# Carrying a norm's square sum across a layer boundary, tile by tile, in a two-layer diffusion backbone

## The chip, the cores and the metric

One core of a Trainium2 chip runs the whole program: 256 context and 256 latent tokens, model width 1024, two layers. The metric is the device time of one execution in microseconds (us). The engines are TensorE (PE) for matrix products, VectorE (DVE), ScalarE (ACT) and GpSimd (POOL) for elementwise work, and SyncE (SP), whose queue issues most loads from HBM.

## The reference, cut to what matters

Each layer is a token-mixing part (an input projection `z`, four branches, gates, an output projection `w_o`) and a gated feed-forward part (`up`, a three-tap convolution, a gate, `down`). Around both stand norms, modulated by vectors that come from the condition:

```
def rmsnorm(x, g):
    y = x * rsqrt(mean(x * x, axis=-1) + NORM_EPS)
    return y * g
def modulate(h, shift, scale):
    return h * (1 + scale) + shift
```

At the boundary of the layers this is computed, with y the result of `down` in layer 0:

```
x = x + gate0 * rmsnorm(y, norm_ffn_post[0])
h = modulate(rmsnorm(x, norm_mix_pre[1]), shift1, scale1)
z = h @ w_in[1]
```

shift, scale and gate are slices of `silu(c) @ ada_w + ada_b`, a product with one row for context and one for latent tokens.

## The kernel before, in words

**Layout.** Channels lie on the 128 partitions, tokens in the free dimension. The stream X is eight tiles of 128 channels by 512 tokens. Layer 1 computes only the 256 latent columns where the context is no longer needed, so its tiles of `z` have 256 or 512 columns.

**Split products.** PE multiplies in a reduced form of float32. Weights and activations are split into a high part (`whi`, and index 0 of HR, H2, UA, UB; a copy on ACT) and a low part (`wlo`, index 1; a subtraction on DVE), and each 128x128 block takes three products: hi·hi, hi·lo, lo·hi. `project` (L2182) does this for one output tile; `project_first` (L2200) does it for several tiles abreast, k by k for the first five k (`ABREAST`), so that PE can start while the activations are still being split; then each tile's last three k in turn.

**Weights.** SP loads 1 MB blocks into a ring of three slots (`RING`). A slot is loaded again when both its halves have been split, or, for modulation blocks, when PE has used it. `split_until(n)` (L990 on ACT, L1512 on DVE) splits the next halves in a fixed order into `SPLIT` = 3 buffers that turn, with nine in all where `extra` gives more room (`half_plan`, L355).

**The order of the work** is written out by hand. `job_list` (L217) numbers all jobs of PE; each engine's program repeats the order, and waits are on semaphore counts that follow from these numbers. `bank_plan` gives each job one of eight PSUM banks in turn.

**Modulation blocks.** `fill_plan` (L176) spreads 48 products `mod` (each 1 MB of ada_w, 16 short products with 32 rows of the array) and their transpositions `modt` over places where PE would wait. `before` lists the places for layer 0's later blocks and layer 1's first eight, `after` those for layer 1's others. In `before` three of them stand at the end of layer 0 (`("end", 0, 0)`), and the first of `after` stands in layer 1's first norm (`("gap", 1, 0)`). The norm of layer 1 needs all of its first eight.

**The boundary of the layers.** For each tile of `down`, ACT writes its square and a copy F; DVE adds the squares of six tiles. PE's product with a matrix of ones (L2172, in `sum_squares`) sums over the channels, ACT takes the root as Ln and Exp (`norm_root`, L983 and L986), and DVE's `residual` (L1573, its operations L1579 and L1585) scales F and adds it to X. Then ACT squares the eight tiles of X into YB, PE sums them (again L2172), and three weight halves of layer 1's input projection are split (L1006, L1519) ahead of ACT's second root. `norm_apply` (L1552) on DVE and `norm_finish` (L1023) on ACT make the input: X times the root (L1571, into Z), shift and gain (L1035), high part (L1041), low part (L1558, into HR). DVE's low part trails by two tiles. In `norm_finish` ACT's order is

```
for i in range(KT + 1):
    if i < KT:
        act.wait_ge(h_half, 8 * no + i + 1)
        ...
    if i:
        act.wait_ge(h_full, 8 * no + i)
        act.activation(dst[:, 0, i - 1, c0:c1], src[:, i - 1, c0:c1], ACT.Copy).then_inc(h_hi, 1)
```

so that the high part of tile i - 1 comes behind shift and gain of tile i. `project_first` then begins with the three tiles 12, 13 (256 columns) and 14 (512 columns) of `z`.

**A fusion that is there already.** Between layer 0's `wo` and `up` (`FUSED` = (0,)) the square sum of the new X isn't taken from X. With o the tile of `wo` and r its root, sum((x + r·a·o)²) is sum(x²) + 2r·sum(x·a·o) + r²·sum((a·o)²). The three sums and that of o² are gathered per tile while the next tile is projected (ACT L1411 to L1422, DVE L2030 to L2044), PE sums each over the channels (L2616 to L2624), DVE combines them (L2051 to L2058), and ACT takes the second root (L1432, L1433). Then DVE goes tile by tile: scale L2064, add to X L2069, norm L2073, low part L2077; ACT does shift and gain (L1441) and, right behind it, the high part (L1445).

## Time and profile before

| | |
|---|---|
| median of 2 runs | 1672.07 us (1670.36 to 1673.78) |
| the profiled execution | 1662.92 us |
| its span, first to last instruction | 1661.1 us |
| mean granted TensorE clock | 0.979 |
| busy: PE, DVE, ACT, POOL | 96%, 56%, 48%, 19% |

The profile is of one execution. Its times count from the first instruction. Busy shares are of the span; PE's matmuls are pipelined and their ends are modelled, so the start of one to the start of the next is the better measure of pace. The granted clock is 1.00 at 2.4 GHz and 0.50 at 1.2 GHz.

### The profile page before, as it was taken

The numbers are of one execution on the slowest core, as the hardware profiler recorded it, in microseconds if no ns is written. First come the engines' busy times: TensorE is split into PE (matmuls) and PEld (weight loads), VectorE is DVE, ScalarE is ACT, GpSimd is POOL, SyncE is SP. The second block draws the span as 40 slices with busy tenths as digits, with TensorE's granted clock in tenths as the row PEclk, the third lists the DMA queues.
The fourth block names the chain that finished last, engine by engine and source line by source line (L and its number), as shares of the span: only waits on it lengthen the run. The fifth ranks groups of instructions, "written<-read, shape, count | busy, mean of one in ns | idle before, by whom it ended". The sixth has DMA issues, their size and how long they took to land.

```text
span 1661.1 us, 33301 instructions
## 1 busy us (share of the span) xinstructions
PE 1586.9 (96%) x14192; PEld 1325.4 (80%) x14192; DVE 926.4 (56%) x1473; ACT 793.1 (48%) x1311; POOL 313.2 (19%) x256
## 2 busy tenths in 40 slices
PE   6999999999999999999999998999988899999997
PEld 3788767767778886888888885987777789799997
DVE  3273455565465478655553226645766365577754
ACT  4332456473454366434343226425765354566652
POOL 0160235322110000211222000402433120012201
PEclk8999999998999999999999999999999999999999
DMA  9752334223853261333226343933413394635463
GB/s 335 185 170 82 114 109 155 79 93 98 269 206 102 89 215 51 102 102 101 83 71 113 102 133 102 285 102 123 151 38 129 109 311 142 226 130 178 166 179 113
DMA packets 230738, 234.43 MB, mean 141 GB/s; under 512 B 6144, under 2 KB 217472, under 8 KB 230592
## 3 DMA queue, kind: packets, MB, share of 16 engines
q1 hardware_dynamic: 210720, 190.09, 35.0%
q0 software_dynamic: 15264, 35.92, 7.8%
q10 hardware_dynamic: 4608, 6.29, 1.1%
q8 instruction: 114, 1.87, 0.4%
q14 instruction: 32, 0.26, 0.0%
HBM read 216.55 MB, written 15.73 MB: 140 GB/s over the span
## 4 chain that ended last, share of the span: by engine, by line
PE 69%; DVE 4%; ACT 2%; issue 2%; DMA 2%; POOL 0%; ACTq 0%; DVEq 0%
PE ps L2191 16%; PE ps L2192 16%; PE ps L2193 16%; PE ps L2592 2%; PE ps L2426 2%; PE ps L2438 1%; PE ps L2238 1%; PE ps L2478 1%; PE ps L2214 1%; PE ps L2215 1%; PE ps L2216 1%; PE ps L2585 1%; PE ps L2587 1%; PE ps L2586 1%; PE ps L2400 1%
## 5 line engine op out<-in xcount | busy, mean ns | idle before, releaser
L1006 ACT ACTIVATE whi<-ring 128x1024 fp32r<-128x1024 f32 (+1 forms) x264 | 274.9, 1045 | 492.3 <-PE ps L2193 445.8
L1519 DVE TENSOR_TENSOR wlo<-ring,whi 128x1024 fp32r<-128x1024 f32 (+1 forms) x264 | 326.5, 1241 | 182.6 <-ACT whi L1006 181.9
L2191 PE MATMUL ps<-H,whi 128*128 128x256 f32 (+1 forms) x640 | 214.4, 335 | 1.8 <-DVE wlo L1519 1.8
L2192 PE MATMUL ps<-H,whi 128*128 128x256 f32 (+1 forms) x640 | 214.2, 335 | 0.0
L2193 PE MATMUL ps<-H,wlo 128*128 128x256 f32 (+1 forms) x640 | 214.2, 335 | 0.0
L2191 PE MATMUL ps<-HR,whi 128*128 128x512 f32 (+1 forms) x568 | 202.8, 357 | 0.5 <-DVE wlo L1519 0.3
L2193 PE MATMUL ps<-HR,wlo 128*128 128x512 f32 (+1 forms) x568 | 199.0, 350 | 0.0
L2192 PE MATMUL ps<-HR,whi 128*128 128x512 f32 (+1 forms) x568 | 198.9, 350 | 0.0
L2191 PEld LDWEIGHTS ps<-H,whi 128*128 128x128 f32 x640 | 121.5, 190 | 14.4 <-issue 1.9
L2193 PEld LDWEIGHTS ps<-H,wlo 128*128 128x128 f32 x640 | 121.5, 190 | 12.2
L2192 PEld LDWEIGHTS ps<-H,whi 128*128 128x128 f32 x640 | 121.5, 190 | 12.0
L2191 PEld LDWEIGHTS ps<-HR,whi 128*128 128x128 f32 x568 | 108.2, 190 | 18.1 <-issue 3.8
L2192 PEld LDWEIGHTS ps<-HR,whi 128*128 128x128 f32 x568 | 108.3, 191 | 14.1 <-issue 0.7
L2193 PEld LDWEIGHTS ps<-HR,wlo 128*128 128x128 f32 x568 | 108.2, 191 | 14.0
L898 POOL TENSOR_SCALAR pr<-pr,stat 128x512 f32<-128x512 f32 (+1 forms) x48 | 74.7, 1567 | 231.9 <-DVE stat L1791 231.9
L2191 PE MATMUL ps<-UA,whi 128*128 128x512 f32 (+1 forms) x320 | 107.7, 337 | 0.3 <-DVE wlo L1519 0.3
L2193 PE MATMUL ps<-UA,wlo 128*128 128x512 f32 (+1 forms) x320 | 107.5, 336 | 0.0
L2192 PE MATMUL ps<-UA,whi 128*128 128x512 f32 (+1 forms) x320 | 107.5, 336 | 0.0
L960 POOL TENSOR_TENSOR CU<-CU,rs 128x512 f32<-128x512 f32 (+1 forms) x22 | 39.3, 1786 | 294.5 <-ACT rs L1487 294.5
L2191 PE MATMUL ps<-HG,whi 128*128 128x512 f32 (+1 forms) x256 | 87.9, 343 | 1.2 <-DVE YB L1934 1.0
L2193 PE MATMUL ps<-HG,wlo 128*128 128x512 f32 (+1 forms) x256 | 86.0, 336 | 0.0
L2192 PE MATMUL ps<-HG,whi 128*128 128x512 f32 (+1 forms) x256 | 86.0, 336 | 0.0
(361 smaller groups left out, 3138.8 us busy)
## 6 DMA issues: line engine op xcount, KB each, us to landing
ring<-in_ffn_up SPq DMA_DIRECT2D x44, 1024.0 KB, 5.0
ring<-in_w_gate SPq DMA_DIRECT2D x32, 1024.0 KB, 5.6
ring<-in_ada_w SPq DMA_DIRECT2D x32, 1024.0 KB, 5.2
ring<-in_w_in SPq DMA_DIRECT2D x24, 1024.0 KB, 7.1
ring<-in_ffn_down SPq DMA_DIRECT2D x32, 512.0 KB, 3.7
ada<-in_ada_w SPq DMA_DIRECT2D x8, 1024.0 KB, 12.3
WB<-in_w_branch POOLq DMA_DIRECT2D x8, 1024.0 KB, 6.6
ring<-in_w_o SPq DMA_DIRECT2D x8, 1024.0 KB, 5.1
```

Of the source, the lines that this page charges most:

```text
L898: pool.tensor_scalar(pr[:, u % 4, 0:nk], pr[:, u % 4, 0:nk], stat[:, 2, u % 4:u % 4 + 1], None, ALU.mult).then_inc(p_ready, 1)
L960: pool.tensor_tensor(u, u, (rs, rt)[j % 2][:, c0:c1], ALU.mult).then_inc(u_ready, 1)
L1006: act.activation(whi[HALF_SLOT[m]][:, 0:kn, :], ring[:, SLOT[raw] % RING, 0:kn, P * half:P * half + P], ACT.Copy).then_inc(hi_done, 1)
L1519: dve.tensor_tensor(wlo[HALF_SLOT[m]][:, 0:kn, :], ring[:, SLOT[raw] % RING, 0:kn, P * half:P * half + P], whi[HALF_SLOT[m]][:, 0:kn, :].b ...
L2191: pe.matmul(o[:, c0:c1], hi[:, i, :], part(0, k), start=(k == 0), stop=False)
L2192: pe.matmul(o[:, c0:c1], hi[:, i, :], part(1, k), start=False, stop=False)
L2193: last = pe.matmul(o[:, c0:c1], lo[:, i, :], part(0, k), start=False, stop=(k == kn - 1))
L2214: pe.matmul(o, hi[:, k, :], part(0, k)[:, c0:c1], start=(k == 0), stop=False)
L2215: pe.matmul(o, hi[:, k, :], part(1, k)[:, c0:c1], start=False, stop=False)
L2216: last = pe.matmul(o, lo[:, k, :], part(0, k)[:, c0:c1], start=False, stop=(k == KT - 1))
L2426: last = pe.transpose(o[:, b, :], TN[:, p, b, :, :].rearrange("p y n -> p (y n)"), K("ident"))
L2592: last = pe.matmul(o[:, c0:c1], wb[:, 2 * i + k, P * (j % 2):P * (j % 2) + P], YB[:, 2 * i + k, c0:c1], start=(k == 0), stop=(k == 1))
```

## The change

It applies the fusion also to the boundary of the layers: new jobs `("tot", l, q)`, sums gathered in the loop over `down` into SQF and a new buffer XD, the combination and the tile-by-tile norm on DVE. ACT's side of the last part stays `norm_finish`. ACT's loop over `down` is preceded by three waits. The first three weight splits of layer 1 move ahead of the last `down` tile's reading, with a tenth split buffer; the fourth comes behind the norm. One modulation block with its transposition moves from the end of layer 0 into layer 0's attention, and one from layer 1's first norm into layer 1's attention. `project_first` gets idle products, on the matrix of ones: 5 ahead of layer 1's input projection, 3 ahead of the up projection of each layer.

```diff
+IDLE = {"z": 5, "up": 3}
...
-    before = [("att", 0, i) for i in (4, 10, 16, 22, 28)] + chunks(0) \
-        + [("gap", 0, 1)] * 2 + [("gap", 0, 2)] * 2 + [("end", 0, 0)] * 3
-    after = [("gap", 1, 0), ("att", 1, 4)] + chunks(1) + [("gap", 1, 1)] * 2 + [("gap", 1, 2)] * 2
+    before = [("att", 0, i) for i in (4, 8, 14, 18, 24, 28)] + chunks(0) \
+        + [("gap", 0, 1)] * 2 + [("gap", 0, 2)] * 2 + [("end", 0, 0)] * 2
+    after = [("att", 1, 4), ("att", 1, 8)] + chunks(1) + [("gap", 1, 1)] * 2 + [("gap", 1, 2)] * 2
...
-        jobs += [("ss", l, 0)] + FILL.get(("gap", l, 0), [])
+        jobs += [("ss", l, 0)] * (l - 1 not in FUSED)
...
-        jobs += [("ss", l, 3)] + FILL.get(("end", l, 0), [])
+        jobs += [("tot", l, q) for q in (1, 2, 3, 0)] if l in FUSED else [("ss", l, 3)]
+        jobs += FILL.get(("end", l, 0), [])
...
-        if job == ("ss", 1, 0):
-            for t in Z_ORDER[:SPLIT]:
-                slots.setdefault(("w_in", 1, t // 2), len(slots))
+        if job in MOD_END:
+            slots.setdefault(("w_in", 1, Z_ORDER[2 * MOD_END.index(job)] // 2), len(slots))
...
+        extra[HALF[blocks_of(("z", l + 1, Z_ORDER[2]))[0]]] = FIRST + SPLIT
...
 # ScalarE, start of layer 1
-                for i in range(KT if l else 0):
-                    act.wait_ge(x_ready, 8 + i + 1)
-                    square(YB[:, i, :], X[:, i, :])
                 if l:
-                    split_until(half_no(("z", l, Z_ORDER[0])) + SPLIT)
-                    norm_root(l, 0)
-                    fill(("gap", l, 0))
                     norm_finish(l, 0, Z, HR)
+                    split_until(half_no(("z", l, Z_ORDER[0])) + SPLIT + 1)
...
 # ScalarE, loop over down
+                if l in FUSED:
+                    f = len(FUSED) + FUSED.index(l)
+                    act.wait_ge(gains_ready, 4 * l + 3)
+                    act.wait_ge(x_ready, 16 * l + 8)
+                    act.wait_ge(u_lo, (l + 1) * FT)
                 for j in range(KT):
                     split_until(half_no(("down", l, j)) + (5 if j < KT - 1 else 3))
+                    if l in FUSED:
...
+                        act.activation(XD[:, min(j, 1), c0:c1], X[:, j, c0:c1], ACT.Square).then_inc(x2_ready, 1)
+                        if j == KT - 1:
+                            split_until(half_no(("z", l + 1, Z_ORDER[0])) + SPLIT)
                     s = filled(act, ("down", l, j))
...
+                        act.activation(SQF[:, t, c0:c1], s[:, c0:c1], ACT.Square).then_inc(s1_ready, 1)
+                        for x in streams(l):
+                            ins = act.activation(F[:, j, 256 * x:256 * x + 256], s[:, 256 * x:256 * x + 256], ACT.Copy,
+                                                 scale=amod[:, 3, j, x:x + 1])
...
+                        act.activation(SQF[:, t + 1, c0:c1], F[:, j, c0:c1], ACT.Square).then_inc(s3_ready, 1)
...
+                    act.activation(rs[:, c0:c1], rt[:, c0:c1], ACT.Exp, scale=-0.5).then_inc(root_ready, 1)
+                    fill(("end", l, 0), slice(0, 1))
+                    act.wait_ge(total_ready, f + 1)
+                    link(act.activation(rt[:, c0:c1], SQF[:, 4, c0:c1], ACT.Ln, bias=eps[:, 0:1], scale=1.0 / DM))
+                    act.activation(SQF[:, 5, c0:c1], rt[:, c0:c1], ACT.Exp, scale=-0.5).then_inc(root_ready, 1)
+                    fill(("end", l, 0), slice(1, None))
...
 # VectorE, behind down of layer 0
+                    def scaled_down(i):
+                        dve.tensor_tensor(F[:, i, c0:c1], F[:, i, c0:c1], r1, ALU.mult).then_inc(scaled, 1)
+
+                    def next_x(i):
+                        dve.wait_ge(scaled, 16 * l + 8 + i + 1)
+                        dve.tensor_tensor(X[:, i, c0:c1], X[:, i, c0:c1], F[:, i, c0:c1], ALU.add).then_inc(x_ready, 1)
+
+                    def next_normed(i):
+                        dve.wait_ge(x_ready, 16 * l + 8 + i + 1)
+                        dve.tensor_tensor(Z[:, i, c0:c1], X[:, i, c0:c1], r2, ALU.mult).then_inc(h_half, 1)
+
+                    scaled_down(0)
+                    next_x(0)
+                    fill(("end", l, 0))
+                    gains(l + 1, (0,))
+                    dve.wait_ge(root_ready, norm_no(l + 1, 0) + 1)
+                    next_normed(0)
+                    for i in range(KT):
+                        if i + 1 < KT:
+                            scaled_down(i + 1)
+                            next_x(i + 1)
+                            next_normed(i + 1)
+                        dve.wait_ge(h_hi, 16 * (l + 1) + i + 1)
+                        dve.tensor_tensor(HR[:, 1, i, c0:c1], Z[:, i, c0:c1], HR[:, 0, i, c0:c1].bitcast(F32),
+                                          ALU.subtract).then_inc(h_ready, 1)
...
 # TensorE
-            def project_first(names, part, cs, made):
+            def project_first(names, part, cs, made, idle):
...
+                for _ in range(idle):
+                    pe.matmul(outs[0][:, 0:256], K("ones"), con[:, 0:256], start=True, stop=True)
```

## Rows read from the trace of the kernel before

**Rows 1.** The page, part 1: busy us, share of the span, instructions.
```profile
PE 1586.9 (96%) x14192; PEld 1325.4 (80%) x14192; DVE 926.4 (56%) x1473; ACT 793.1 (48%) x1311; POOL 313.2 (19%) x256
```

**Rows 2.** Timeline of PE at the boundary: start, us, what, idle before and releaser.
```profile
1003.33 1.97 PE L2172 MATMUL ps<-SQF,con 128*128 128x512 f32 x4
...
1005.23 1.07 PE L2238 MATMUL ps<-ring,cpad 128*32 128x256 f32 x16
...
1006.77 1.07 PE L2238 MATMUL ps<-ring,cpad 128*32 128x256 f32 x16
...
1027.43 0.55 PE L2214 MATMUL ps<-HR,whi 128*128 128x256 f32 x1 [6.46 <-DVE HR L1558]
...
1037.46 0.28 PE L2214 MATMUL ps<-HR,whi 128*128 128x256 f32 x1
...
1040.28 0.39 PE L2214 MATMUL ps<-HR,whi 128*128 128x512 f32 x1
...
1040.96 0.39 PE L2191 MATMUL ps<-HR,whi 128*128 128x512 f32 x1
```

**Rows 3.** Windows over three seams, with the granted clock.
```profile
core 0: us, PE busy (x) PEld busy (x) DVE busy (x) ACT busy (x) POOL busy (x), PEclk, DMA share, GB/s
643.30:646.60 3.30, 3.30 (x9) 2.56 (x8) 3.20 (x6) 2.02 (x4) 0.00 (x0) 0.50 0.02 5
1453.40:1458.90 5.50, 5.50 (x26) 5.50 (x27) 4.53 (x15) 4.79 (x12) 0.00 (x0) 0.50 0.07 24
1027.40:1032.20 4.80, 4.77 (x17) 4.38 (x18) 4.17 (x7) 4.80 (x11) 0.00 (x0) 0.50 0.00 0
```

**Rows 4.** Timelines of PE, DVE, ACT between layer 0's wo and up.
```profile
629.10 1.02 PE L2616 MATMUL ps<-SQB,con 128*128 128x512 f32 x2
...
642.55 0.47 PE L2214 MATMUL ps<-H,whi 128*128 128x512 f32 x1 [1.89 <-DVE H L2077]
...
635.94 0.43 DVE L2058 TENSOR_SCALAR SQB<-SQB 128x512 f32<-128x512 f32 x1
...
647.78 0.68 DVE L2064 TENSOR_TENSOR OB<-OB,rs 128x512 f32<-128x512 f32 x1
648.50 0.69 DVE L2069 TENSOR_TENSOR X<-X,OB 128x512 f32<-128x512 f32 x1
649.22 0.69 DVE L2073 TENSOR_TENSOR OB<-X,SQB 128x512 f32<-128x512 f32 x1
649.83 0.69 DVE L2077 TENSOR_TENSOR H<-OB,H 128x512 fp32r<-128x512 f32 x1
...
637.39 0.71 ACT L1432 ACTIVATE rt<-SQB,eps 128x512 f32<-128x512 f32 x1
638.14 0.63 ACT L1433 ACTIVATE SQB<-rt 128x512 f32<-128x512 f32 x1
...
649.95 1.10 ACT L1441 ACTIVATE OB<-OB,mod,amod 128x256 f32<-128x256 f32 x2 [0.90 <-DVE OB L2073]
```

**Rows 5.** Timelines of DVE and ACT at the boundary of the layers.
```profile
1019.77 3.50 DVE L1519 TENSOR_TENSOR wlo<-ring,whi 128x1024 fp32r<-128x1024 f32 x3 [0.21 <-ACT whi L1006]
...
1029.60 0.69 DVE L1558 TENSOR_TENSOR HR<-Z,HR 128x512 fp32r<-128x512 f32 x1 [0.21 <-ACT HR L1041]
...
1027.97 1.08 ACT L1035 ACTIVATE Z<-Z,mod,amod 128x256 f32<-128x256 f32 x2
1028.95 0.61 ACT L1041 ACTIVATE HR<-Z 128x512 fp32r<-128x512 f32 x1
```

**Rows 6.** Windows over the attention of layer 0 and of layer 1.
```profile
165.00:315.00 150.00, 149.38 (x877) 109.79 (x875) 77.82 (x156) 79.23 (x164) 55.07 (x40) 1.00 0.38 125
1130.00:1205.00 75.00, 69.86 (x562) 57.34 (x560) 54.87 (x95) 54.57 (x101) 31.14 (x17) 1.00 0.42 138
```

**Rows 7.** DMA issues: KB each, median us from issue to landing.
```profile
ring<-in_w_in SPq DMA_DIRECT2D x24, 1024.0 KB, 7.1
```

**Rows 8.** Timeline of PE, first product of layer 1's up projection.
```profile
1453.36 0.55 PE L2214 MATMUL ps<-H,whi 128*128 128x256 f32 x1 [1.21 <-DVE H L1558]
```

More of the change, by code:

```diff
@@ L197 @@
 FILL = fill_plan()
+MOD_END = [job for job in FILL["end", 0, 0] if job[0] == "mod"]
 MOD_GAP = [job[1:] for l in range(2) for k in (1, 2) for job in FILL["gap", l, k] if job[0] == "mod"]
@@ L380, in half_no, with z_split @@
     return HALF[blocks_of(job)[0]]
+def z_split(l, n):
+    if l == 0:
+        ahead = FIRST if max(n, 0) < SPLIT else SPLIT
+    else:
+        ahead = SPLIT + 1 if n < 2 else SPLIT
+    return half_no(("z", l, Z_ORDER[0])) + n + 1 + ahead
 def fused_split(l, j):
@@ L2131, in _ @@
                 product_lo(FT - 1)
+                f = len(FUSED) + l
                 for j in range(KT):
                     split_until(half_no(("down", l, 0)) + min(3 * j + 6, 3 * KT))
[L2134 to L2140 removed]
+                    if l in FUSED:
+                        t = tile_of_sums(j)
+                        dve.wait_ge(x2_ready, 8 * f + j + 1)
+                        if j:
+                            if j > 1:
+                                dve.wait_ge(x2_added, 7 * f + j - 1)
+                            dve.tensor_tensor(XD[:, 0, c0:c1], XD[:, 0, c0:c1], XD[:, 1, c0:c1], ALU.add).then_inc(x2_added, 1)
+                        if j == KT - 1:
+                            split_until(half_no(("z", l + 1, Z_ORDER[0])) + SPLIT)
+                        emptied(dve, ("down", l, j))
+                        p2 = SQF[:, 7 if j else 6, c0:c1]
+                        if j > 1:
+                            dve.wait_ge(sums_added, 7 * f + j - 1)
+                        dve.tensor_tensor(p2, X[:, j, c0:c1], F[:, j, c0:c1], ALU.mult).then_inc(p2_ready, 1)
+                        if j:
+                            dve.wait_ge(p2_ready, 8 * f + j + 1)
+                            ins = dve.tensor_tensor(SQF[:, 6, c0:c1], SQF[:, 6, c0:c1], p2, ALU.add)
+                        if j == KT - 1:
+                            ins.then_inc(sums_added, 1)
+                        elif j:
+                            dve.wait_ge(s3_ready, 8 * f + j + 1)
+                            dve.tensor_tensor(SQF[:, 0:2, c0:c1], SQF[:, 0:2, c0:c1], SQF[:, t:t + 2, c0:c1], ALU.add)\
+                               .then_inc(sums_added, 1)
+                    elif 0 < j < KT - 1:
+                        sum_square(3, SQF, j)
@@ new lines, in _ @@
+                if l in FUSED:
+                    r1, r2, w = rs[:, c0:c1], SQF[:, 5, c0:c1], SQF[:, 4, c0:c1]
+                    part = lambda q: filled(dve, ("tot", l, q))[:, c0:c1]
+                    dve.wait_ge(root_ready, norm_no(l, 3) + 1)
+                    dve.tensor_tensor(w, part(2), r1, ALU.mult).then_inc(frees(("tot", l, 2)), 1)
+                    emptied(dve, ("tot", l, 2))
+                    dve.scalar_tensor_tensor(w, part(3), 2.0, w, ALU.mult, ALU.add).then_inc(frees(("tot", l, 3)), 1)
+                    emptied(dve, ("tot", l, 3))
+                    link(dve.tensor_tensor(w, w, r1, ALU.mult))
+                    dve.tensor_tensor(w, w, part(0), ALU.add).then_inc(frees(("tot", l, 0)), 1)
+                    emptied(dve, ("tot", l, 0))
+                    dve.tensor_scalar(w, w, 0.0, None, ALU.max).then_inc(total_ready, 1)
+                    def scaled_down(i):
[8 more added lines that the diff above has]
+                    next_x(0)
+                    fill(("end", l, 0))
+                    gains(l + 1, (0,))
[9 more added lines that the diff above has]
+                                          ALU.subtract).then_inc(h_ready, 1)
+                else:
+                    for j in range(KT):
+                        emptied(dve, ("down", l, j))
+                    residual(l, 3, F)
+                    fill(("end", l, 0))
+                    dve.wait_ge(x_ready, 16 * l + 16)
@@ L2639, in _ @@
                             made=None if j else (u_lo, FT * l))
-                sum_squares(l, 3, SQF)
+                if l in FUSED:
+                    f = len(FUSED) + FUSED.index(l)
+                    pe.wait_ge(sums_added, 7 * f + 6)
+                    last = tile_of_sums(KT - 1)
+                    for q, t, made in ((1, last, s1_ready), (2, last + 1, s3_ready)):
+                        o = job(("tot", l, q))[:, c0:c1]
+                        pe.matmul(o, K("ones"), SQF[:, q - 1, c0:c1], start=True, stop=False)
+                        pe.wait_ge(made, 8 * (f + 1))
+                        done(pe.matmul(o, K("ones"), SQF[:, t, c0:c1], start=False, stop=True))
+                    pe.wait_ge(sums_added, 7 * (f + 1))
+                    o = job(("tot", l, 3))[:, c0:c1]
+                    done(pe.matmul(o, K("ones"), SQF[:, 6, c0:c1], start=True, stop=True))
+                    pe.wait_ge(x2_added, 7 * (f + 1))
+                    o = job(("tot", l, 0))[:, c0:c1]
+                    done(pe.matmul(o, K("ones"), XD[:, 0, c0:c1], start=True, stop=True))
+                else:
+                    sum_squares(l, 3, SQF)
                 fill(("end", l, 0))
```

58 lines of the change are left out of this document (32 added, 26 removed).

## The prediction

> **What bounds the kernel now.** I read the page's busy line first: TensorE (PE) works in 96% of the span [rows 1], so a change pays only where PE stands still, or where its clock is low. Next came PE's timeline at the seam of the two layers. The last projection of layer 0 ends in the square sum at 1003.33 us, and the first product of layer 1's input projection starts at 1027.43 us, after 6.46 us of plain idleness released by VectorE (DVE); the three tiles that are worked abreast end at 1040.96 us, where the ordinary projections begin [rows 2]. At full clock a step of three products takes 0.68 us with 512 columns (1040.28 to 1040.96) and 0.36 with 256 (four such steps and three of 512 fill 1037.46 to 1040.96), so one k of the three tiles takes 0.68 + 2 x 0.36 = 1.4 us and eight take 11.2. They took 13.5. The windows with the clock say why: for 4.8 us from 1027.4 the granted clock was 0.50 [rows 3], which is 1.2 GHz, and half of that, 2.4 us, is lost. So the seam is a chain: ones-product, root, residual of eight tiles, squares, second root, eight normed tiles. The work that PE does inside it fills time and does not set it.
>
> **The model for the new seam.** The kernel has the same fusion already, between layer 0's output projection and its up projection. There the last product is followed by the ones-product at 629.10 [rows 4]. I lay that stretch over the new seam: 1003.33 - 629.10 = 374.23 us are added to its times.
>
> **Part 1: the sums and the roots.** During the eight down tiles ScalarE (ACT) and DVE take on squares, products and sums of each tile, on DVE five times 512 columns at some 0.7 us [rows 5], 3.5 us in all, on ACT less. A down tile keeps PE busy for 22 x 0.68 = 15 us, so this is hidden; uncovered it would cost its 3.5 us at the last tile only, which the model contains. Of the three waits that ACT takes ahead of the loop two are on constants of layer 0, met long ago; the third, on the last hidden tile's lower half, is one that PE's first down tile needs too. I take nothing; if it is late, the split queued behind it on ACT has the first down tile's 15 us. The three weight splits that stand in the old chain (three DVE splits in 3.50 us from 1019.77 [rows 5]) go ahead of the last down tile. Their slots come free while that tile is worked, and they have its 15 us.
> In the model the clamped total starts at 635.94 and takes 0.43, so it is there at 1010.6. The logarithm follows, 0.75 later the exponential, 0.63 long [rows 4]: second root at 1012.0. Behind it comes the last modulation block: ACT's row copy, PE's transposition, DVE's add and the gain. Its nearest row is a whole modulation block with a transposition, 1.54 (1005.23 to 1006.77 [rows 2]). Ends: nothing, if all of it is ready before the root, and 1.54; I take 1.5, since the copy starts only behind the exponential. The first normed tile N0 starts at 1013.5. In the kernel before that stood at 1023.3, where the three splits end [rows 5]. The fusion wins 9.8 us here.
>
> **Part 2: tile by tile.** This is where I expect it to be lost. DVE now does, for tile i+1, scale, add to X, norm; then it waits for ACT's high part of tile i and subtracts. In the existing fusion ACT copies the high part of tile i right behind its shift and gain. The seam calls the old helper, whose loop is: shift and gain of tile i+1, then the high part of tile i. So high part i needs normed tile i+1, which DVE has only just made, and DVE stands while ACT does both. In the kernel before, DVE's subtraction trailed by two tiles, and only 0.21 us showed [rows 5].
> One turn, start of a norm to start of the next: ACT starts 0.73 after the norm starts (649.22 to 649.95 [rows 4]); its copy starts 0.98 later (1027.97 to 1028.95), DVE's subtraction 0.65 after that (1029.60 [rows 5]); the scale follows the subtraction by 0.61, the add by 0.72, the next norm by 0.72 (647.78, 648.50, 649.22, 649.83 [rows 4]). Sum 2.36 + 2.05 = 4.41 us. The fusion at the up projection needs 0.72 + 0.72 + 0.61 + 0.60 = 2.65.
> N1 is 2.05 after N0; N7 is six turns of 4.41 later, at 1013.5 + 2.05 + 26.5 = 1042.0; the subtraction of tile 6 starts 2.36 later, that of tile 7 0.61 behind it and takes 0.69. All of Z is split at 1045.7. Of the last tiles PE then has left what stands between 1037.46 and 1040.96, 3.5 us at full clock [rows 2]: end of the three tiles 1049.2, which is 8.2 us later than before.
>
> **Part 3: the clock in that stretch.** PE gets 1.4 us of work (2.8 at half clock) every 4.41 us. No stretch of the trace shows such a pattern for long. Rows 3 show three seams in which light modulation products and 1 to 6 us of idleness went before, and each was followed by 3.3 to 5.5 us at 0.50 although PE was then busy throughout. In the sparse stretch half clock is free, since 2.8 is below 4.41. In the dense work behind 1045.7 it costs half its length. Ends: nothing, and 3.5 us (all that is left at half, 7.0 for 3.5). I take 2.4, what the same seam loses before: the end is 1051.6 and the seam 10.6 us longer. The five idle products ahead of it cost at most 0.48 us each at full clock (two of twice the width fill 1003.33 to 1005.23 [rows 2]), 2.4 in all, and run while PE waits: nothing for their own time.
> The Trainium skill, TensorE: Matmul & The Clock Gate, "HAM oscillation — how this bites in real kernels", tells of a loop of about 2 us of products and then 3 to 5 us of waiting, in which every burst starts at the low clock. By that rule the outcome is rival 2; the trace holds no such loop to confirm it.
>
> **Part 4: what is moved.** One modulation block with its transposition goes from the seam into layer 0's attention, one block from the seam into layer 1's. In layer 0's attention PE idles 0.6 of 150 us, in layer 1's 5.1 of 75 [rows 6]. The first costs 1.5 (ends 0.9, if it fills all the idleness, and 1.54); the second, 1.07 by its row [rows 2], may be covered: 0 to 1.1, I take 0.5. Their DMAs are not new; each stands in SP's queue between gate loads, at a mean DMA share of 0.38 and 0.42 [rows 6], which leaves room. SP also waits, for the second load behind the fourth tile's weights, until that tile is split, and that split now comes behind the whole norm, at about 1048. A load of w_in takes 7.1 us [rows 7], a split some 2.3 (a third of 3.50 on DVE [rows 5], about as much on ACT ahead of it), so the seventh tile of z is ready at 1057.4; PE reaches it at 1051.6 + 5.4 + 2 x 2.9 = 1062.8. Hidden by 5 us.
>
> **Part 5: idle products at the up projection.** Three, 1.4 us together. In layer 0 PE idles 1.89 us there [rows 4], so they fit; if they keep the clock up, half of 3.3 us is won [rows 3]: 0 to -1.7, I take -0.8. In layer 1 the gap is 1.21 [rows 8]: 0.2 late at full clock, 1.6 late if the clock has fallen, and up to half of 5.5 won [rows 3]: +1.6 to -2.8, I take -0.5. Together -1.3.
>
> **Sum.** 10.6 + 1.5 + 0.5 - 1.3 = +11.3 us. The profiled execution took 1662.92 us, 1.8 above its span, and lies 9.2 below the median of the two timed runs; the difference should carry over: 1672.07 + 11.3 = 1683.4 us (and 1674.2 for a profiled execution like this one).
>
> **Rivals.**
> 1. *The clock stays at 2.4 GHz through the sparse stretch.* For it: five full-size products go ahead, and a gap never exceeds 3.0 us; at 1027.43 it took 6.46 us of idleness and more. Against: at the up projection it fell after 1.89 us of idleness. Then the 2.4 goes: +8.9, 1681.0 us.
> 2. *The whole remainder runs at 1.2 GHz.* A burst of 1.4 us and 3.0 us of waiting, seven times, leave the clock at half, and it does not come back before 1052.7: 3.5 instead of 2.4. For it: all three seams [rows 3] stayed at half for 3.3 us or more under dense work, as long as the remainder itself. Against: in the last tiles the work is denser. +12.4, 1684.5 us.
> 3. *The wait for the high part does not show (the other side).* Place: DVE's subtraction of tile i. If ACT's high part were there before DVE has finished the norm of tile i+1, a turn would take 2.65 us. All tiles are then split at 1013.5 + 8 x 2.65 + 0.7 = 1035.4, PE ends at 1038.9, 2.1 us earlier than before, and the sum is -2.1 + 0.7 = -1.4: 1670.7, not slower. It decides from a turn t of about 3.0 us, where 1013.5 + 2.05 + 6t + 2.36 + 0.69 + 3.5 reaches 1040.3. For it: the existing fusion keeps this pace. Against: the helper's order, and the trace itself, where each high part follows the next tile's shift and gain [rows 5].
> 4. *The weights behind the seam come late.* If three loads queued at 1048 share the engines and take 12 us instead of 7.1, the seventh tile just fits; each further 1 us is paid. With banks also shifted by the moved jobs, I price it at +4: 1687.4.
> 5. *The sums are not what is fused, or the root stays late,* so that the seam starts as before and still runs at 4.41 a tile: 9.8 more, 1693. All the rows of the model are against it.
>
> **How the numbers follow.** Forecast 0.44, rival 1 0.18, rival 2 0.14, rival 3 0.11, rival 4 0.10, rival 5 0.03. The likeliest has its own range from the ends above: seam 8.2 to 11.7 around its 10.6, attention 0.9 to 2.6, idle products -4.5 to +1.6, rarely all at one end: 1678 to 1688. The range that is to hold 8 in 10 must allow for a median that moves as the profiled execution does, 9 us below the runs, and reaches near rival 3: 1669 to 1690. Two per cent (33 us) is about what a measurement of this kernel tells from no change; no case reaches it: faster 0.01, same 0.96, slower 0.03.
>
> **What would show it.** In the changed profile: first norm of the seam near 1013.5 (10 us earlier, give or take the moved block); DVE idle about 1.75 us ahead of each of seven subtractions, released by ACT's high part; norms 4.41 apart; PE's first product near 1018, its idleness spread over seven gaps of 2 to 3 us; granted clock 0.50 over most of it; ordinary projections 10 us later than before, counted from the last down tile. A turn below 3 us makes the forecast wrong, as does a wait at the seam on weights or a bank. A seam that is right beside a total that isn't would put the error in the attention or in the idle products.

## The result and the profile after

| | before | after |
|---|---|---|
| median of the runs beside each other | 1667.97 us (11 runs, 1663.9 to 1679.07) | 1679.07 us (12 runs, 1674.58 to 1683.75) |
| the profiled execution, its span | 1662.92, 1661.1 us | 1678.35, 1676.2 us |

The ratio is 1.0059 with an interval of 1.0038 to 1.0080: 9.8 us slower, between 6.3 and 13.3, and within two per cent. The profiled executions differ by more, 15.4 us, because that of before was a quick one. A second profiled execution of the kernel before (below) took 1667.19 us.

The page's busy line of the changed kernel:

```profile
PE 1586.5 (95%) x14206; PEld 1324.3 (79%) x14206; DVE 946.4 (56%) x1492; ACT 800.1 (48%) x1327; POOL 313.7 (19%) x256
```

PE's busy time is that of before within 0.4 us [rows 1]. So the added time is idleness of PE. Its timeline at the boundary of the layers (start, us, what, idle before and releaser) shows where:

```profile
1007.15 1.02 PE L2750 MATMUL ps<-SQF,con 128*128 128x512 f32 x2
...
1016.65 2.40 PE L2311 MATMUL ps<-con 128*128 128x256 f32 x10
1022.58 0.39 PE L2319 MATMUL ps<-HR,whi 128*128 128x256 f32 x1 [3.53 <-DVE HR L2236]
...
1027.01 0.58 PE L2319 MATMUL ps<-HR,whi 128*128 128x256 f32 x1 [2.75 <-DVE HR L2236]
...
1049.12 0.58 PE L2319 MATMUL ps<-HR,whi 128*128 128x256 f32 x1 [3.41 <-DVE HR L2236]
...
1055.66 0.39 PE L2294 MATMUL ps<-HR,whi 128*128 128x512 f32 x1
```

From the ones-product to the ordinary projections it is now 1055.66 - 1007.15 = 48.5 us, against 37.6 in [rows 2]: 10.9 more. I call this stretch the seam below. The single idle time of 6.46 us ahead of the first product has become seven of 1.5 to 3.5 us, all released by DVE's subtraction. DVE's timeline in the same stretch:

```profile
1017.41 0.69 DVE L2222 TENSOR_TENSOR Z<-X,SQF 128x512 f32<-128x512 f32 x1
1018.02 0.69 DVE L2214 TENSOR_TENSOR F<-F,rs 128x512 f32<-128x512 f32 x1
1018.74 0.69 DVE L2218 TENSOR_TENSOR X<-X,F 128x512 f32<-128x512 f32 x1
1019.47 0.69 DVE L2222 TENSOR_TENSOR Z<-X,SQF 128x512 f32<-128x512 f32 x1
1021.84 0.69 DVE L2236 TENSOR_TENSOR HR<-Z,HR 128x512 fp32r<-128x512 f32 x1 [1.68 <-ACT HR L1056]
...
1023.89 0.69 DVE L2222 TENSOR_TENSOR Z<-X,SQF 128x512 f32<-128x512 f32 x1
...
1046.01 0.69 DVE L2222 TENSOR_TENSOR Z<-X,SQF 128x512 f32<-128x512 f32 x1
1048.37 1.29 DVE L2236 TENSOR_TENSOR HR<-Z,HR 128x512 fp32r<-128x512 f32 x2 [1.68 <-ACT HR L1056]
```

Norms L2222 start 4.42 us apart (1019.47, 1023.89, ... 1046.01), and each of the seven waits ahead of the subtraction L2236 is 1.68 us long and ends with ACT's high part L1056. ACT stands too, as its timeline shows for one turn; the high part (L1056) starts only behind the shift and gain of the next tile (L1050), which itself waited 2.82 us for DVE's norm:

```profile
1024.62 1.09 ACT L1050 ACTIVATE Z<-Z,mod,amod 128x256 f32<-128x256 f32 x2 [2.82 <-DVE Z L2222]
1025.62 0.61 ACT L1056 ACTIVATE HR<-Z 128x512 fp32r<-128x512 f32 x1
```

Neither engine is full: they hand one tile to and fro. The windows over the attention of layer 0, over the seam by the granted clock, and over what follows (us, busy time of PE, PEld, DVE, ACT, POOL, then the clock, as in [rows 3]):

```profile
178.20:320.40 142.20, 141.18 (x863) 102.39 (x864) 75.51 (x156) 77.91 (x164) 57.16 (x42) 1.00 0.40 131
...
1023.60:1033.80 10.20, 5.95 (x21) 4.41 (x19) 6.31 (x10) 3.55 (x7) 0.00 (x0) 0.53 0.00 0
1033.80:1040.70 6.90, 2.67 (x14) 1.63 (x13) 3.85 (x6) 2.88 (x6) 0.00 (x0) 0.96 0.00 0
1040.70:1054.40 13.70, 8.07 (x31) 6.57 (x30) 9.36 (x17) 7.07 (x11) 1.49 (x2) 0.52 0.23 56
...
1055.66:1070.00 14.34, 14.34 (x91) 12.81 (x90) 4.79 (x5) 5.17 (x8) 0.89 (x1) 1.00 1.14 350
```

The clock was at half for two stretches of the seam, 10.2 and 13.7 us long; each lies some 0.5 us later than the edges of its window, which is why the windows say 0.53, 0.96 and 0.52. Where the second ends shows in PE's own pace:

```profile
1054.20 0.63 PE L2320 MATMUL ps<-HR,whi 128*128 128x512 f32 x1
1054.62 0.50 PE L2321 MATMUL ps<-HR,wlo 128*128 128x512 f32 x1
1054.96 0.39 PE L2319 MATMUL ps<-HR,whi 128*128 128x512 f32 x1
```

Products of 512 columns start 0.42 us apart up to 1054.62 and 0.23 apart from 1054.96 on, so the clock rose at about 1054.8. Half clock covers the first 5.7 of the 6.5 us of dense work that remain at 1049.12. Behind the seam PE is busy without a gap: no weights are late.

The same stretches, laid beside those of the kernel before, give the account. The attention of layer 0, from its first transposition to its last product, took 142.2 us; the matching window of the kernel before is

```profile
177.70:317.80 140.10, 138.66 (x844) 101.20 (x844) 75.25 (x155) 77.71 (x163) 57.48 (x42) 1.00 0.38 125
```

so 2.1 us more. The attention of layer 1 took 83.2 us, against 85.2 and 82.7 in two executions of before, and 82.3 in one of the kernel before with the moved blocks alone (run 4 below): nothing that the block can be charged with. At the up projection of layer 1, from the first square sum's product behind the output projection to the last step of the tiles abreast, it was 23.9 us against 26.1 and 26.3: 2.2 less. At that of layer 0, from the first ones-product to the same step, 39.8 against 41.7 and 40.1: 0.2 to 1.9 less. Together 10.9 + 2.1 - 2.2 - (0.2 to 1.9) = 8.9 to 10.6 us, and the runs say 9.8. The sum leaves out what the stretches between may add, above all the one from layer 0's attention to `wo` (run 5).

### The profile page after: what moved, and what is told of

It is laid out like the page before. It is cut to its first block and busy times, and to the rows that moved or that the text cites. A ratio compares the mean times of both kernels' runs of the same rounds, so it can differ in the third digit from the quotient of the medians.

```text
span 1676.2 us, 33375 instructions
## 1 busy us (share of the span) xinstructions
PE 1586.5 (95%) x14206; PEld 1324.3 (79%) x14206; DVE 946.4 (56%) x1492; ACT 800.1 (48%) x1327; POOL 313.7 (19%) x256
```

## Experiments

Theory: the turn of 4.42 us comes from the order in `norm_finish`, the half clock costs some 2.4 us at the end, and the moved blocks and idle products make up the rest. Rivals: something else of the per-tile form holds the turn; the moved blocks or the clock cost most of it. Ratios are to the kernel before, in runs on the same chip.

| run | ratio (interval) | median us | seam us | us of it at half clock |
|---|---|---|---|---|
| before; before again | | | 37.6; 37.3 | 6.8; 6.8 |
| the change | 1.0059 (1.0038 to 1.0080) | 1679.07 | 48.5 | 23.9 |
| high part at once | 1.0010 (0.9989 to 1.0030) | 1668.62 | 36.4 | 3.4 |
| low part trails by two | 0.9987 (0.9967 to 1.0007) | 1665.40 | 36.0 | 10.2 |
| no idle products | 1.0059 (1.0036 to 1.0082) | 1676.60 | 47.3 | 34.1 |
| moved blocks alone | 1.0029 (1.0009 to 1.0049) | 1671.88 | 37.2 | 10.2 |
| seam kept warm | 1.0016 (0.9997 to 1.0036) | 1674.13 | 46.2 | 0 |
| GpSimd scales, VectorE reordered | 0.9968 (0.9948 to 0.9987) | 1666.32 | 32.9 | 13.7 |
| VectorE reordered alone | 0.9955 (0.9938 to 0.9972) | 1662.38 | 33.2 | 3.4 |
| GpSimd scales four | 0.9965 (0.9942 to 0.9989) | 1663.25 | 35.4 | 10.2 |

**1. The high part at once.** In the place of `norm_finish` ACT gets its own loop, the order of the existing fusion:

```diff
-                    norm_finish(l, 0, Z, HR)
+                    act.wait_ge(gains_ready, 4 * l)
+                    for i in range(KT):
+                        act.wait_ge(h_half, 16 * l + i + 1)
+                        for x in (0, 1):
+                            v = Z[:, i, 256 * x:256 * x + 256]
+                            ins = act.activation(v, v, ACT.Identity, bias=mod[:, l, i, x:x + 1], scale=amod[:, 0, i, x:x + 1])
+                        ins.then_inc(h_full, 1)
+                        act.wait_ge(h_full, 16 * l + i + 1)
+                        act.activation(HR[:, 0, i, :], Z[:, i, :], ACT.Copy).then_inc(h_hi, 1)
```

> The changed kernel, but ScalarE makes the high part of each tile at the seam right behind that tile's shift and gain. My theory (VectorE stands for the high part because it comes behind the next tile's shift and gain): norms 2.65 us apart instead of 4.42, VectorE's idleness of 1.68 us ahead of each subtraction gone, seam from the ones-product to the first ordinary projection 35 to 36 us instead of 48.5, total 12 to 13 us below the changed kernel and 2 to 4 us below the kernel before (ratio to it 0.998). Rival (the turn is set by the four VectorE operations and semaphore latencies whatever ScalarE's order): turn stays above 4 us, total as the changed kernel, ratio 1.006.

DVE's timeline, one turn:

```profile
1020.87 0.69 DVE L2230 TENSOR_TENSOR Z<-X,SQF 128x512 f32<-128x512 f32 x1
1021.48 0.68 DVE L2244 TENSOR_TENSOR HR<-Z,HR 128x512 fp32r<-128x512 f32 x1
1022.08 0.68 DVE L2222 TENSOR_TENSOR F<-F,rs 128x512 f32<-128x512 f32 x1
1022.80 0.69 DVE L2226 TENSOR_TENSOR X<-X,F 128x512 f32<-128x512 f32 x1
1023.53 0.69 DVE L2230 TENSOR_TENSOR Z<-X,SQF 128x512 f32<-128x512 f32 x1
```

There is no idle time ahead of the subtraction (L2244), and the turn, from one norm to the next, is 1023.53 - 1020.87 = 2.66 us. ACT's copy of a tile begins as soon as its own shift and gain are done, and no longer behind those of the next tile:

```profile
1020.73 0.63 ACT L1106 ACTIVATE HR<-Z 128x512 fp32r<-128x512 f32 x1
1021.60 1.09 ACT L1103 ACTIVATE Z<-Z,mod,amod 128x256 f32<-128x256 f32 x2 [0.24 <-DVE Z L2230]
```

The seam is 12.1 us shorter than the change's, and the whole loss goes: the time is that of the kernel before, where I had expected 2 to 4 us less. By stretches the seam gives 1.2 us, the up projection of layer 1 1.8 (24.3 against 26.1), and the attention takes 2.1 back: 0.9 less, which the interval holds. What the fusion wins ahead of the first norm is then spent on eight turns of 2.65, which each carry scale, add, norm and low part; before, scale and add had been done earlier.

**2. The low part trails by two.** ACT is left as in the change; DVE norms two tiles ahead instead of one:

```diff
+                    scaled_down(1)
+                    next_x(1)
+                    next_normed(1)
                     for i in range(KT):
-                        if i + 1 < KT:
-                            scaled_down(i + 1)
-                            next_x(i + 1)
-                            next_normed(i + 1)
+                        if i + 2 < KT:
+                            scaled_down(i + 2)
+                            next_x(i + 2)
+                            next_normed(i + 2)
```

> The changed kernel with ScalarE untouched; VectorE instead makes the low part two tiles behind its norms. My theory: the wait is hidden by the next tile's three operations, turn 2.65 us, seam 35 to 37 us, total within 1 us of e1. Rival (the order on ScalarE costs ScalarE itself the time): turn above 3 us, seam over 40 us, total between e1 and the changed kernel.

DVE's timeline:

```profile
1026.89 0.69 DVE L2222 TENSOR_TENSOR Z<-X,SQF 128x512 f32<-128x512 f32 x1
1027.50 0.68 DVE L2239 TENSOR_TENSOR HR<-Z,HR 128x512 fp32r<-128x512 f32 x1
...
1029.54 0.69 DVE L2222 TENSOR_TENSOR Z<-X,SQF 128x512 f32<-128x512 f32 x1
```

Again 2.65 us and no wait, with ACT's order unchanged. The median is 3.2 us below run 1's where I had expected at most 1, but the intervals of the two ratios overlap. Either side of the handover is enough to mend it, so the stall was the pair: ACT one tile late and DVE only one tile ahead.

**3. No idle products.**

```diff
-IDLE = {"z": 5, "up": 3}
+IDLE = {"z": 0, "up": 0}
```

> The changed kernel without idle products in all three places. My theory: they keep the granted clock up at both up projections and hardly matter at the seam, where it falls anyway: without them 3.4 us at 0.50 in layer 0's up and 5 to 7 us in layer 1's, which costs 1.7 and 2 to 3 us; at the seam 0 to 1 us; total 4 us above the changed kernel (ratio to before 1.008). Rival (the clock stayed up in the one profile by chance of phase): total within 1 us of the changed kernel.

I had expected this run some 4 us above the change, and it is not: the two ratios are equal. The window over its seam:

```profile
1016.50:1050.60 34.10, 18.15 (x60) 13.80 (x60) 21.73 (x35) 14.58 (x26) 1.50 (x2) 0.51 0.03 7
```

The clock fell at once and stayed at half for 34.1 us, through all the sparse turns (by PE's pace it, too, lasts some 0.6 us beyond its window). It was full again at 1051.3, though, 2.1 us before the ordinary projections at 1053.45, where in the profile of the change it came back only 0.8 us before them. So its seam is even 1.2 us shorter. Half clock costs only where it meets dense work, and when it comes back matters more than how long it lasts. At the up projections: the tiles abreast of layer 0 took 26.6 us from first to last step with no idle product, as with three; those of layer 1 took 10.9 instead of 8.4, at half clock. So of the 4 us that I had expected the 1.7 of layer 0 didn't come, the 2.5 of layer 1 did, and the seam gave 1.2 back; what is left, 1.3 us, is less than these runs can tell. Three idle products at layer 1's up projection are worth some 2 us. In layer 0 the first profile of before lost the clock (28.3 us), but the other three without idle products there (runs 3, 4 and 5) did not (26.6 each), so no gain there is shown.

**4. The moved blocks alone,** in the kernel before:

```diff
-    before = [("att", 0, i) for i in (4, 10, 16, 22, 28)] + chunks(0) \
-        + [("gap", 0, 1)] * 2 + [("gap", 0, 2)] * 2 + [("end", 0, 0)] * 3
-    after = [("gap", 1, 0), ("att", 1, 4)] + chunks(1) + ...
+    before = [("att", 0, i) for i in (4, 8, 14, 18, 24, 28)] + chunks(0) \
+        + [("gap", 0, 1)] * 2 + [("gap", 0, 2)] * 2 + [("end", 0, 0)] * 2
+    after = [("att", 1, 4), ("att", 1, 8)] + chunks(1) + ...
```

> The kernel before with the modulation blocks moved as in the change, and nothing else. My theory: layer 0's attention is bound by TensorE and gets 1.5 to 2.1 us longer, layer 1's 0 to 1 us, and the seam gains nothing, since it is a chain in which these products stood beside other work: total +2 us (ratio 1.001). Rival (moved loads or shifted banks cost more, which would explain the 6 us by which the changed profile is later at layer 0's output projection): +4 to +6 us, ratio 1.003.

PE's timeline at its seam:

```profile
1006.08 1.98 PE L2172 MATMUL ps<-SQF,con 128*128 128x512 f32 x4
...
1030.17 0.55 PE L2214 MATMUL ps<-HR,whi 128*128 128x256 f32 x1 [7.46 <-DVE HR L1558]
```

The first product comes 24.1 us behind the ones-product, as in [rows 2]; PE is only idle for longer ahead of it. The blocks had stood under the chain of DVE and ACT and cost nothing there; in the attention one costs 2.1 us (142.2 against 140.1). The runs say 4.8 us, between 1.5 and 8.2. That holds the 2.1, but the middle lies where the rival had put it (4 to 6 us), so a further cost of the moved blocks outside the attention and the seam is not excluded; run 5 shows where it could be.

**5. The kernel before once more,** for a second profile.

> The kernel before, unchanged, for a second profile. The first profile of it spent 311.3 us between the last product of layer 0's attention and the ones-product behind its output projection; four profiles with the moved blocks spent 313.2 to 320.1. If that stretch merely varies from execution to execution (the granted clock falls at other places), this profile shows over 312 us. If the moved blocks lengthen it, 311 to 312 again. The attention of layer 0, first transposition to last product of its values, is 140.1 again against 142.1 to 142.3 with the moved block.

It took 1667.19 us. Its seam is 37.3 and its attention of layer 0 140.1 us, as in the first; the stretch from there to the ones-product of `wo` took 313.6 instead of 311.3. Over all profiles here this stretch, in which no kernel has a product more or less, takes 311 to 321 us. Among the nine profiles with the moved blocks it goes with the granted clock: 313.1 us at a mean of 0.99 (run 9), 316.2 at 0.98 (run 1), 320.2 at 0.96 (run 2), 321.1 at 0.95 (run 7). That can make two profiles differ by more than most edits, and is why the account above goes stretch by stretch. The two of the kernel before, 311.3 at 0.97 and 313.6 at 0.98, are 0.8 to 4.9 us below those of the change (314.4) and of run 1 (316.2), both at 0.98. So the moved blocks may cost some us here too; two profiles can't show it, and the expectation of this run, that over 312 us would mean mere variation, was too simple a test.

**6. The seam kept warm.** The change with three idle products, into a bank that is free, ahead of six of the seven waits:

```diff
+                        for _ in range(3 if 0 < k < KT - 1 and names[0][0] == "z" else 0):
+                            pe.matmul(spare[:, 0:256], K("ones"), con[:, 0:256], start=True, stop=True)
                         pe.wait_ge(made[0], made[1] + k + 1)
```

> The changed kernel with three idle products (1.3 us) in a free bank ahead of the wait for each of tiles 1 to 6 at the seam, so that TensorE has 2.7 us of work in each turn of 4.4. It prices the clock alone. My theory: the clock stays at 1.00 through the turns, which stay at 4.42; only the remainder behind the last tile runs at full clock, and the seam is 46 us instead of 48.5: total 2.4 us below the changed kernel. Rival (the seam is as long because the products run at half clock throughout): the seam falls below 42 us, total 6 us or more below.

The window over its seam, and one turn of PE:

```profile
1019.00:1056.00 37.00, 23.71 (x122) 18.80 (x122) 24.21 (x40) 16.23 (x29) 1.49 (x2) 1.00 0.11 30
```

```profile
1026.45 1.46 PE L2324 MATMUL ps<-con 128*128 128x256 f32 x6
1029.37 0.39 PE L2326 MATMUL ps<-HR,whi 128*128 128x256 f32 x1 [1.46 <-DVE HR L2236]
```

The clock stays at 1.00 while the turn stays at 4.42, and the seam is 46.2 us. The half clock thus cost 48.5 - 46.2 = 2.3 us of the change's seam; from the last subtraction's start to the ordinary projections it is 4.3 us instead of 6.7, and all that goes before is equal. The whole time says more: 1.0016 is 7.2 us below the change's 1.0059, which is what the rival had for the total, though the seam is as the theory had it. The up projection of layer 1 accounts for 1.0 of it (22.9 us against 23.9, with the same three idle products in both); where the other 4 us come from, no run shows.

**7. GpSimd scales, and VectorE is reordered.** On top of run 1:

```diff
 # GpSimd
+                if l in FUSED:
+                    pool.wait_ge(root_ready, norm_no(l, 3) + 1)
+                    for i in range(KT):
+                        ...
+                        pool.tensor_tensor(F[:, i, c0:c1], F[:, i, c0:c1], rs[:, c0:c1], ALU.mult).then_inc(scaled, 1)
 # VectorE
-                    scaled_down(0)
                     next_x(0)
-                    fill(("end", l, 0))
-                    gains(l + 1, (0,))
+                    next_x(1)
                     dve.wait_ge(root_ready, norm_no(l + 1, 0) + 1)
                     next_normed(0)
+                    fill(("end", l, 0))
+                    gains(l + 1, (0,))
                     for i in range(KT):
                         if i + 1 < KT:
-                            scaled_down(i + 1)
-                            next_x(i + 1)
                             next_normed(i + 1)
+                        if i + 2 < KT:
+                            next_x(i + 2)
```

> e1 with the eight scalings of the down result at the seam on GpSimd, behind the first root, and VectorE's norms ahead of the modulation gain, one tile's addition ahead. VectorE then has three operations a tile. My theory (with the wait gone, VectorE's operations set the turn): turn 1.83 us, first norm 8.8 us behind the ones-product instead of 10.2, seam 28 to 31 us instead of 36.3, total 6 us below e1, ratio to the kernel before 0.997. Rival (GpSimd and VectorE slow each other down, or GpSimd's operation is over 2 us long beside VectorE's): turn 2.2 us or more, VectorE's operations above their 0.69, seam 33 us or more, total as e1.

Timelines of POOL and of DVE:

```profile
1017.52 11.86 POOL L978 TENSOR_TENSOR F<-F,rs 128x512 f32<-128x512 f32 x8 [117.87 <-ACT rs L1548]
```

```profile
1018.69 0.69 DVE L2219 SCALAR_TENSOR_TENSOR SQF<-ps,SQF 128x512 f32<-128x512 f32 x1 [0.17 <-PE ps L2765]
1019.41 1.16 DVE L2221 TENSOR_TENSOR SQF<-SQF,rs 128x512 f32<-128x512 f32 x1
1020.61 0.69 DVE L2222 TENSOR_TENSOR SQF<-SQF,ps 128x512 f32<-128x512 f32 x1
...
1021.93 3.42 DVE L2228 TENSOR_TENSOR X<-X,F 128x512 f32<-128x512 f32 x2
1025.28 1.75 DVE L2232 TENSOR_TENSOR Z<-X,SQF 128x512 f32<-128x512 f32 x1
...
1031.06 0.68 DVE L2232 TENSOR_TENSOR Z<-X,SQF 128x512 f32<-128x512 f32 x1
```

This is the first version that beats both kernels, but the seam is 32.9 us where I had expected 28 to 31. While GpSimd works (to 1029.4), DVE's adds and norms take 1.7 us in place of 0.68, and 0.68 again as soon as it is done. The two instructions that read one operand from PSUM (L2219 and L2222, `ps`) are not slowed even beside GpSimd; the one between them, with both in SBUF, is. The Trainium skill, SBUF — State Buffer, "Who interferes with whom", has this as a rule: a VectorE instruction with two SBUF inputs contends with a GpSimd instruction that reads SBUF, and the shared port is an exclusive lock. The trace agrees on which instructions are slowed; it gives each some 1.0 us more. Two parts were edited at once here, so the next two runs part them.

**8. VectorE reordered alone.** Run 7 with the scalings on DVE again, each ahead of its `next_x`. Shown is DVE's part against the change; ACT's is that of run 1:

```diff
                     scaled_down(0)
                     next_x(0)
-                    fill(("end", l, 0))
-                    gains(l + 1, (0,))
+                    scaled_down(1)
+                    next_x(1)
                     dve.wait_ge(root_ready, norm_no(l + 1, 0) + 1)
                     next_normed(0)
+                    fill(("end", l, 0))
+                    gains(l + 1, (0,))
                     for i in range(KT):
                         if i + 1 < KT:
-                            scaled_down(i + 1)
-                            next_x(i + 1)
                             next_normed(i + 1)
+                        if i + 2 < KT:
+                            scaled_down(i + 2)
+                            next_x(i + 2)
```

> The high part at once, and on VectorE the order of the run with GpSimd (scale and add of tiles 0 and 1 ahead of the second root, the first norm ahead of the gains, scale and add of tile i+2 behind the norm of tile i+1), but with all scalings back on VectorE. It tells how much of that run's gain was the order. Theory (the order is most of it): first norm some 9 us behind the ones-product, turn 2.65 us, ones-product to ordinary projections 34 us, against 36.3 with the high part at once and the change's order and 33.0 with GpSimd's scalings; time 2.3 us below the run with the high part at once. Rival (GpSimd's scalings are most of it): the turn of 2.65 and ScalarE's part leave the seam at 36 us, and the time is that of the run with the high part at once.

PE's and DVE's timelines:

```profile
1005.87 1.02 PE L2761 MATMUL ps<-SQF,con 128*128 128x512 f32 x2
...
1039.05 0.39 PE L2305 MATMUL ps<-HR,whi 128*128 128x512 f32 x1
```

```profile
1015.70 0.68 DVE L2230 TENSOR_TENSOR Z<-X,SQF 128x512 f32<-128x512 f32 x1
...
1017.00 0.69 DVE L2230 TENSOR_TENSOR Z<-X,SQF 128x512 f32<-128x512 f32 x1
...
1019.54 0.68 DVE L2230 TENSOR_TENSOR Z<-X,SQF 128x512 f32<-128x512 f32 x1
```

The seam is 33.2 us, as good as with GpSimd: the order was the whole gain. Two tiles are scaled and added while the second root is under way, the first norm no longer waits for the last modulation vector, and DVE then works without a gap at 2.54 us a turn. The runs say 7.5 us faster than the kernel before (4.7 to 10.4), the best version here. The seam accounts for 4.4 (37.6 - 33.2), the up projection of layer 1 in this profile for 2.8 (23.3 against 26.1), the attention takes 2.1 back; the sum, 5.1, or up to 7.0 with the up projection of layer 0, lies inside the interval. The 2.8 are the idle products' and not the fusion's.

**9. GpSimd scales four.** Run 7, but GpSimd scales tiles 0 to 3 alone:

```diff
-                    for i in range(KT):
+                    for i in range(4):
...
+                        if i + 2 >= 4 and i + 2 < KT:
+                            dve.tensor_tensor(F[:, i + 2, c0:c1], F[:, i + 2, c0:c1], r1, ALU.mult).then_inc(scaled, 1)
```

> The same order, with GpSimd scaling tiles 0 to 3 alone, while VectorE combines the sums and waits for the second root, and VectorE scaling tiles 4 to 7 in its own turn. Theory (VectorE's instructions are long only while GpSimd works): GpSimd ends near the second root, the first norms take 0.68 us instead of 1.7, turns of 1.8 us for two tiles and of 2.65 us from then on, seam 32.7 us, 1.3 below the run with the order alone and no more than the 33.0 of the run with all eight on GpSimd. Rival (VectorE loses as much as GpSimd takes from it even then, because the combination of the sums is made long and the second root late): seam 34 us or more.

Timelines of POOL and DVE, and the window over the end of the seam:

```profile
1009.27 5.59 POOL L978 TENSOR_TENSOR F<-F,rs 128x512 f32<-128x512 f32 x4 [117.87 <-ACT rs L1548]
```

```profile
1013.67 2.35 DVE L2228 TENSOR_TENSOR X<-X,F 128x512 f32<-128x512 f32 x2
1015.94 0.68 DVE L2232 TENSOR_TENSOR Z<-X,SQF 128x512 f32<-128x512 f32 x1
```

```profile
1033.80:1040.60 6.80, 5.78 (x20) 5.10 (x21) 5.30 (x9) 3.57 (x5) 1.49 (x2) 0.53 0.66 158
```

GpSimd is done 5.6 us after it began, ahead of the first norm, and the norms take 0.68 us as the theory had it. But the adds beside it took 2.35 instead of 1.4 us, and the first norm is 10.2 us behind the ones-product instead of 9.8. The last subtraction starts 28.3 us behind the ones-product, against 28.8 in run 8: 0.5 us won where I had expected 1.3. The seam is longer nevertheless, 35.4 us, because here the clock was at half over the dense end. Its ratio can't be told from that of run 8. GpSimd brought no time that can be measured, in either run.

## Why the prediction was right

**The first norm.** Predicted 10.2 us behind the ones-product (1013.5 - 1003.33), measured 1017.41 - 1007.15 = 10.3. The clamped total, the exponential and the last modulation block stand where the fusion of `wo` had them [rows 4]; the 1.5 us for the block was a good choice, since the row copy does start behind the exponential.

**The turn.** Predicted 4.41, measured 4.42, with seven waits of 1.68 us (predicted 1.75) for ACT's high part. Runs 1 and 2 show the cause by taking it away from either side, and both land at the 2.65 us that rows 4 gave for the existing fusion. Rival 3 was the right account of a kernel that has this order mended, not of this one: it put that kernel at 1670.7, or 1.4 below before, and run 1 measured no difference.

**Gathering the sums.** Part 1 took nothing for gathering them under the down tiles. That held: from the ones-product of `wo` to that of `down` it was 372.3 us, against 374.2 and 372.6, and all but 0.1 of these differences lies at the up projection.

**The clock.** Predicted half clock over most of the sparse turns, free there, and 2.4 us lost at the end. Measured 23.9 us of half clock in two stretches, with 6.9 us at full between them, and 2.3 us lost, by run 6. Rival 1 is out, since the clock fell; but rival 2, the whole remainder at half, was near: all but 0.8 us of it ran so. When the clock comes back differs between runs: in run 3 it was 2.1 us before the ordinary projections, here 0.8. That the loss came out so near the 2.4 is in part luck. The "HAM oscillation" section of the Trainium skill's TensorE: Matmul & The Clock Gate says that bursts of some 2 us with waits of 3 to 5 us between them each start at the low clock. The trace has shorter waits, 1.5 to 3.4 us, and agrees in part: of the six bursts ahead of the dense work three began at half clock (1027.01, 1031.43, 1044.70) and three at full (1022.58, 1035.86, 1040.27), while in run 3 all began at half. With 1.4 us of idle products behind each burst (run 6) none did.

**The moved blocks.** The first was put at 1.5 us with ends of 0.9 and 1.54 and cost 2.1, above both ends. The block itself, 16 more modulation products and 4 more of its transposition, took the 1.54 us of [rows 2]. The rest stands where a block used to be and no longer is. In the trace of before PE idles 0.62 us behind that block, at 228.8, and then does four transpositions (L2348, `ps<-Z`) in 1.06 us; in that of the change the same four, at 229.18 (L2451), take 2.37, and the third waits for ACT's `sg`. That is 0.6 us more, and 1.54 + 0.6 makes the 2.1. My upper end was the block's own time; what the blocks had covered at their old places I had not asked. The second was put at 0.5 and costs nothing that can be seen.

**The idle products.** At layer 1's up projection -0.5 was predicted and -2.2 measured, inside the ends of +1.6 and -2.8. I had thought the clock might fall all the same; it didn't. At layer 0's -0.8, measured -0.2 to -1.9 against the two profiles of before, and by run 3 nothing. For these I took a middle between two levels that a clock can only have one of, and it was the weakest part of the working.

**Weights behind the seam.** No gap, as predicted. But the seventh tile's half of w_in was split only at 1061.6, when its load landed, 54.5 us behind the ones-product where I had put 51.8 (1055.1 - 1003.33). It was ready at 1064.0 and PE could take it at 1066.9: a cover of 2.9 us, not 5. The load was issued where the working had it, as the fourth tile was split (1051.65), but took 9.9 us instead of 7.1, beside two more loads of w_in and a 1 MB transfer of HR on GpSimd's queue. Of rival 4 the long load came true, and its delay of PE did not: it was closer than it looked.

**The sum.** 10.6 + 1.5 + 0.5 - 1.3 = 11.3 predicted; 10.9 + 2.1 + 0 - (2.4 to 4.1) = 8.9 to 10.6 measured by stretches and 9.8 by the runs. The forecast of 1683.4 lies above the 1679.07, mostly because the two runs that it started from were 4.1 us above the later median of the kernel before. That the sum came within 1.5 us is in part luck: the first block was put 0.6 too low, the second 0.5 too high and the gain of the idle products, by these stretches, 1.1 to 2.8 too small, which partly cancel. The seam, 10.6 against 10.9, was right term by term.

## What to carry to other kernels

When a chain between two engines is cut into tiles, write down for each tile which instruction of the one releases which of the other, and in what order each queue has them: a helper that works one tile late, met by a caller that runs only one tile ahead, cost 1.7 us a tile here, more than the fusion had won. The cure was free, on either side. While a root or a modulation vector is under way, let the waiting engine do those parts of the next tiles that don't need it: that order, and nothing on another engine, brought the seam below that of the kernel before by 4.4 us.

## What the runs showed of the hardware

- GpSimd slows VectorE down where both operands are in SBUF. A 128x512 float32 product or sum took DVE 0.68 us alone and 1.7 us beside GpSimd's (run 7), two together 2.35 in run 9; GpSimd took 1.48 for one of the same size (11.86 for eight). With one operand in PSUM DVE stayed at 0.69 (run 7).
- Half clock is free under sparse work. 34.1 us of it (run 3) cost no more than 23.9 us (the change): what counted was how much dense work it met, about 3.2 us in the one seam and 5.7 in the other.
- Nine kernels that do the same from the attention of layer 0 to `wo` took 313 to 321 us for it, with a mean granted clock from 0.99 down to 0.95, so an edit of 2 us is read from its own stretch and not from one profile's total.
